# Norming two of three head groups beside the latent heads' stages, the third at the head of the output projection

**Trace summary.** One profiled execution on the slowest core, in us unless ns is written; L12 is line 12 of the kernel. 1 busy time (PEld: TensorE's weight loads), 2 busy tenths in 40 slices (PEclk: granted clock), 3 DMA queues, 4 the chain that ended last, 5 costly groups with the idle time before them and its releaser, 6 DMA issues. The chain is left out here.

```text
span 3317.7 us, 50480 instructions
## 1 busy us (share of the span) xinstructions
PE 2993.8 (90%) x19996; PEld 2799.5 (84%) x19996; DVE 1575.9 (47%) x2735; ACT 992.2 (30%) x2175; POOL 860.9 (26%) x488
## 2 busy tenths in 40 slices
PE   7998877677999999999999998867679999999998
PEld 6997755456999999999899975636479999999998
DVE  3336655734344444444441474657333444444443
ACT  4224535534311111111232253445433111111111
POOL 3112141113422232223331123311143232222230
PEclk9998968788999999999999997788889999999999
DMA  5110100002511111111131101000034111111111
GB/s 182 37 42 22 40 11 18 1 9 63 169 58 38 51 50 38 40 49 43 51 102 47 41 2 40 10 17 1 13 98 149 51 38 51 38 51 38 51 51 53
DMA packets 181248, 161.79 MB, mean 49 GB/s; under 512 B 17236, under 2 KB 168316, under 8 KB 180860
## 3 DMA queue, kind: packets, MB, share of 16 engines
q1 hardware_dynamic: 181116, 160.02, 15.6%
HBM read 129.97 MB, written 30.13 MB: 48 GB/s over the span
## 5 line engine op out<-in xcount | busy, mean ns | idle before, releaser
L1954 PE MATMUL bank_b<-x_hi,fwhi 128*128 128x352 f32 x2112 | 690.1, 327 | 5.3 <-POOL fwlo L1910 5.3
L1954 PE MATMUL bank_b<-x_hi,fwlo 128*128 128x352 f32 x2112 | 688.4, 326 | 0.0
L1954 PE MATMUL bank_b<-x_lo,fwhi 128*128 128x352 f32 x2112 | 686.7, 325 | 0.0
L1910 POOL TENSOR_TENSOR fwlo<-raw,fwhi 128x1024 fp32r<-128x1024 f32 x132 | 321.9, 2439 | 583.3 <-ACT fwhi L2035 569.2
L1954 PEld LDWEIGHTS bank_b<-x_hi,fwhi 128*128 128x128 f32 x2112 | 399.4, 189 | 6.5 <-POOL fwlo L1910 5.9
L1954 PEld LDWEIGHTS bank_b<-x_lo,fwhi 128*128 128x128 f32 x2112 | 401.7, 190 | 0.0
L1954 PEld LDWEIGHTS bank_b<-x_hi,fwlo 128*128 128x128 f32 x2112 | 398.4, 189 | 0.6
L2143 DVE TENSOR_TENSOR fx<-fx,bank_b 128x352 f32<-128x352 f32 x528 | 275.3, 521 | 233.5 <-PE bank_b L1984 233.5
L1984 PE MATMUL bank_b<-fuhi,fwhi 128*128 128x352 f32 x1056 | 344.1, 326 | 10.2 <-DVE fx L2143 5.7
L1984 PE MATMUL bank_b<-fulo,fwhi 128*128 128x352 f32 x1056 | 344.5, 326 | 0.0
L1984 PE MATMUL bank_b<-fuhi,fwlo 128*128 128x352 f32 x1056 | 344.0, 326 | 0.0
(11 more groups left out here) (410 smaller groups left out, 5965.8 us busy)
## 6 DMA issues: line engine op xcount, KB each, us to landing
raw<-in_w_ffn_up SPq DMA_DIRECT2D x88, 512.0 KB, 3.9
raw<-in_w_ffn_down SPq DMA_DIRECT2D x44, 512.0 KB, 3.6
wraw<-in_w_in SPq DMA_DIRECT2D x18, 984.0 KB, 5.4
xs<-x_between SPq DMA_DIRECT2D x16, 528.0 KB, 4.1
x_between<-xs SPq DMA_DIRECT2D x16, 528.0 KB, 2.6
fx<-x_between SPq DMA_DIRECT2D x2, 4224.0 KB, 13.3
raw<-in_w_out SPq DMA_DIRECT2D x16, 512.0 KB, 5.3
x_between<-fx SPq DMA_DIRECT2D x3, 1408.0 KB, 6.3
```

Of the source, the lines that this page charges most:

```text
L1910: pool.tensor_tensor(self.wlo[:, r], self.raw[:, o % 2], self.whi[:, r].bitcast(F32), ALU.subtract)\
L1954: last = pe.matmul(bank[:, first_bank + t, 0:TN], w[:, role, c, :], x[:, c, self.cols(t)], start=(c == 0 and m == 0), stop=(c == DC - 1 an ...
```

**Old kernel.**

| what | value |
|---|---|
| median of 3 runs | 3323.86 us (3323.02 to 3326.49) |
| profiled execution, its own time | 3319.49 us |
| its span in the profile | 3317.7 us |
| TensorE (PE) busy | 2993.8 us, 90% |
| VectorE (DVE) busy | 1575.9 us, 47% |
| ScalarE (ACT) busy | 992.2 us, 30% |
| GpSimd (POOL) busy | 860.9 us, 26% |
| mean granted TensorE clock | 0.935 of full speed |

**Task.**

```python
y = concat([rmsnorm(y_fox, g[:384]), rmsnorm(y_swa, g[384:768]), rmsnorm(y_mla, g[768:])])
x = x + y @ w_out
h = rmsnorm(x, g_norm2)
a, b = split(h @ w_ffn_up)
x = x + (gelu(causal_conv3(a)) * b) @ w_ffn_down
```

**Patch.**

`norm` is gone; `MixedNorm` takes its place in three parts. (1) In `mla_prepare` GpSimd squares and adds the chunks of fox and swa, TensorE sums them over partitions, and ScalarE makes the inverse roots. (2) In mla's prompt attention each step of its loop also norms one of 18 pieces (chunks 0 to 5, three thirds each) in place on VectorE, copies its high part on ScalarE, and subtracts its low part on GpSimd. (3) The mla group is squared, summed, normed and split in `layer_out`, while TensorE multiplies chunks 0 to 5 of the first two weight blocks; chunks 6 and 7 of these follow. The first two weight blocks are loaded and split in mla's sample attention. The clearing of the layer's semaphores moves ahead of mla's prompt attention. Places in SBUF are exchanged: `yT` and later the feed-forward's `xT` lie where the next layer's low part `k.lo` lies, and so the tail of layer 1 writes a third's low part only once that third of `x` is stored, two thirds later than before.

```diff
-def norm(nc, k, xT, hi, lo, vec, gain, tag, groups, also):
...
+class MixedNorm:
+    GROUPS, EARLY = 2, 6
+    PIECES = EARLY * NT
...
+    def pool_squares(self, pool):
+        own = Steps(pool, self.pool_steps, self.steps0)
+        for g, acc in enumerate(self.acc):
+            a, b, c = (self.y[:, 3 * g + n, :] for n in range(3))
+            own.after(pool.tensor_tensor(acc[:, :], a, a, ALU.mult))
+            own.after(pool.tensor_tensor(self.sq[0][:, :], b, b, ALU.mult))
+            own.after(pool.tensor_tensor(self.sq[1][:, :], c, c, ALU.mult))
+            own.after(pool.tensor_tensor(acc[:, :], acc[:, :], self.sq[0][:, :], ALU.add))
+            own.after(pool.tensor_tensor(acc[:, :], acc[:, :], self.sq[1][:, :], ALU.add))
...
+    def vector(self, dve, n):
+        if 0 <= n < self.PIECES:
+            c, at = self.piece(n)
+            v = self.y[:, c, at]
+            dve.scalar_tensor_tensor(v, v, self.gain[:, c:c + 1], self.roots[:, c // 3, at], ALU.mult, ALU.mult)\
+                .then_inc(self.normed, 1)
+
+    def scalar(self, act, n):
+        if 0 <= n < self.PIECES:
+            c, at = self.piece(n)
+            act.wait_ge(self.normed, self.pieces0 + n + 1)
+            act.activation(self.hi[:, c, at], self.y[:, c, at], ACT.Copy).then_inc(self.hi_done, 1)
...
+    def pool_upto(self, pool, upto):
+        for n in range(self.lowered, min(upto, self.PIECES)):
+            c, at = self.piece(n)
+            pool.wait_ge(self.hi_done, self.pieces0 + n + 1)
+            if n:
+                pool.wait_ge(self.lo_done, self.pieces0 + n)
+            pool.tensor_tensor(self.lo[:, c, at], self.y[:, c, at], self.hi[:, c, at].bitcast(F32), ALU.subtract)\
+                .then_inc(self.lo_done, 1)
+            self.lowered = n + 1
...
+    def last_vector(self, dve):
+        for t in range(NT):
+            y = self.y[:, self.EARLY + 1, self.cols(t)]
+            dve.tensor_tensor(self.last_sq[:, 1, self.cols(t)], y, y, ALU.mult).then_inc(self.dve_sq, 1)
+        dve.wait_ge(self.rooted, self.roots0 + 2)
+        for n, t, c in self.last_pieces():
+            v = self.y[:, c, self.cols(t)]
+            dve.scalar_tensor_tensor(v, v, self.gain[:, c:c + 1], self.last_roots[:, self.cols(t)], ALU.mult, ALU.mult)\
+                .then_inc(self.normed, 1)
+        for n, t, c in self.last_pieces():
+            dve.wait_ge(self.hi_done, self.last0 + n + 1)
+            dve.tensor_tensor(self.lo[:, c, self.cols(t)], self.y[:, c, self.cols(t)],
+                              self.hi[:, c, self.cols(t)].bitcast(F32), ALU.subtract).then_inc(self.lo_done, 1)
...
+    def last_sums(self, pe, bank):
+        for t in range(NT):
+            pe.wait_ge(self.pool_steps, self.last_steps0 + t + 1)
+            if t == 2:
+                pe.wait_ge(self.logged, self.last_sums0 + 1)
+            pe.matmul(bank[:, 6 + t % 2, 0:TN], self.k.const[:, C_ONE:C_ONE + P], self.last_sq[:, 0, self.cols(t)],
+                      start=True, stop=True).then_inc(self.summed, 1)
...
 attend_prompt, GpSimd:
                 for n, (j, w) in enumerate(shared):
+                    if beside and j > n:
+                        pool.wait_ge(pool_normed, n)
+                        beside.pool_upto(pool, j - 4)
...
+                if beside:
+                    pool.wait_ge(pool_normed, len(shared))
+                    beside.pool_upto(pool, NU)
 attend_prompt, ends of step m on ScalarE and VectorE:
+                    if beside:
+                        beside.scalar(act, m - 3)
...
+                    if beside:
+                        beside.vector(dve, m - 2)
 attend_sample: SyncE, GpSimd and ScalarE (behind its first unload):
+                if weights:
+                    weights.load_w(sp, 0)
+                    weights.load_w(sp, 1)
...
+                if weights:
+                    weights.low(pool, 0)
+                    weights.low(pool, 1)
...
+                if weights:
+                    weights.high(act, 0)
+                    weights.high(act, 1)
 mla_prepare, GpSimd, end of ScalarE, end of TensorE:
+                pool.wait_ge(zeroed, 4)
+                mixed.pool_squares(pool)
...
+                mixed.scalar_roots(act, psN)
...
+                mixed.sums(pe, psN)
 ProjectOut:
+        early, late = range(mixed.EARLY), range(mixed.EARLY, DC)
+        for m in range(2):
+            pe.wait_ge(self.lo_w[m], 1)
+            for t in range(NT):
+                third(m, t, early)
+            if m == 0:
+                mixed.last_sums(pe, bank)
+        for m in range(2):
+            for t in range(NT):
+                mixed.last_split(pe, t)
+                third(m, t, late).then_inc(self.tile_done[m], 1)
+        for m in range(2, DC):
 Tail:
     def low_part(self, dve, o):
         m, at = self.place(o)
+        if m == 0:
+            dve.wait_ge(self.x_stored[o // DC], 16)
         dve.wait_ge(self.hi_done, o + 1)
+        dve.wait_ge(self.squared, o + 1)
...
     def vector(self, dve, o):
-        if o:
-            self.low_part(dve, o - 1)
-        if o == self.O - 1:
+        if o >= self.BEHIND:
+            self.low_part(dve, o - self.BEHIND)
...
 layer_out, VectorE:
+                    tail.vector_third(dve, 1)
                     front.vector(dve)
+                    tail.vector_third(dve, 2)
 mixers:
+        mla_prepare(nc, k, lay, places, proj, qm, km, vm, mixed)
+        restart(nc, used)
```

More of the change, by code:

```diff
@@ L12 @@
+import itertools
 import math
@@ L149 @@
 class Places:
-    XT, PROJ = 0, 0
-    Y_HI = 33792
-    AX, CB, UHI, ULO = 33792, 42272, 50736, 59184
+    PROJ, Y_HI = 0, 0
+    AX, CB, UHI, ULO = 0, 8480, 16944, 25392
+    F_LO = 33856
     RAW, RSB, SQ, TAIL, TL = 67648, 75840, 80064, 82880, 83232
@@ L160 @@
     HI, LO = 132928, 132928 + 33792
+    XT, Y = LO, LO
     ROW_OF_PROJ = 4 * IN_W
+    CHUNK = 4 * TOK
     def __init__(self, nc, base):
@@ new lines, with __init__, cols, sums @@
+class MixedNorm:
+    GROUPS, EARLY = 2, 6
+    PIECES = EARLY * NT
+    def __init__(self, k, lay, places, yT):
+        self.k, self.y, tag = k, yT, f"_{lay}"
+        self.gain = k.vec[lay][:, V_GM:V_GM + DC]
+        self.hi = places.at("y_hi" + tag, [P, DC, TOK], places.Y_HI, F32R)
+        self.lo = places.at("y_lo" + tag, [P, DC, TOK], places.Y, F32R)
+        row = places.ROW_OF_PROJ
+        self.acc = [places.at(f"yacc{tag}{g}", [P, TOK], g * row) for g in range(self.GROUPS)]
+        self.sq = [places.at(f"ysq{tag}{n}", [P, TOK], (2 + n) * row) for n in range(2)]
+        self.last_sq = places.at("ylsq" + tag, [P, 2, TOK], places.F_LO + self.EARLY * places.CHUNK)
+        self.last_roots = places.at("ylrs" + tag, [P, TOK], places.RSB)
+        sem = k.sems["mix"]
+        (self.pool_steps, self.summed, self.logged, self.rooted, self.normed, self.hi_done, self.lo_done, self.act_sq,
+         self.dve_sq) = (sem[n] for n in ("p", "sum", "ln", "rs", "hf", "hi", "lo", "asq", "dsq"))
+        groups, all_pieces = self.GROUPS, DC * NT
+        self.steps0, self.sums0, self.roots0 = (5 * groups + NT) * lay, (groups + 1) * NT * lay, 2 * lay
+        self.last_steps0, self.last_sums0 = self.steps0 + 5 * groups, self.sums0 + groups * NT
+        self.pieces0, self.last0, self.squares0 = all_pieces * lay, all_pieces * lay + self.PIECES, NT * lay
+    def cols(self, t):
+        return slice(t * TN, (t + 1) * TN)
+    def pool_squares(self, pool):
[7 more added lines that the diff above has]
+            own.after(pool.tensor_tensor(acc[:, :], acc[:, :], self.sq[1][:, :], ALU.add))
+    def sums(self, pe, banks):
+        for n in range(self.GROUPS * NT):
+            g, t = divmod(n, NT)
+            pe.wait_ge(self.pool_steps, self.steps0 + 5 * (g + 1))
+            if n >= 2:
+                pe.wait_ge(self.logged, self.sums0 + n - 1)
+            pe.matmul(banks[:, n % 2, 0:TN], self.k.const[:, C_ONE:C_ONE + P], self.acc[g][:, self.cols(t)],
+                      start=True, stop=True).then_inc(self.summed, 1)
+    def scalar_roots(self, act, banks):
+        for n in range(self.GROUPS * NT):
+            g, t = divmod(n, NT)
+            act.wait_ge(self.summed, self.sums0 + n + 1)
+            act.activation(self.roots[:, g, self.cols(t)], banks[:, n % 2, 0:TN], ACT.Ln, scale=1.0 / (3 * P),
+                           bias=self.k.const[:, C_EPS:C_EPS + 1]).then_inc(self.logged, 1)
+        act.wait_ge(self.logged, self.sums0 + self.GROUPS * NT)
+        act.activation(self.roots[:, :, :], self.roots[:, :, :], ACT.Exp, scale=-0.5).then_inc(self.rooted, 1)
+    def piece(self, n):
+        c, t = divmod(n, NT)
+        return c, self.cols(t)
+    def vector(self, dve, n):
[9 more added lines that the diff above has]
+            act.activation(self.hi[:, c, at], self.y[:, c, at], ACT.Copy).then_inc(self.hi_done, 1)
+    lowered = 0
+    def pool_upto(self, pool, upto):
[7 more added lines that the diff above has]
+            self.lowered = n + 1
+    def last_pieces(self):
```

(188 more changed lines are left out.)

3 lines of the change are left out of this document (1 added, 2 removed).

**After the run.** Faster: a run takes 2.3% less time than it did.

The changed kernel took 3246.05 us (median of 4 runs, 3242.47 to 3254.24) against 3325.16 us before in the same runs: ratio 0.9766, 95% interval 0.9749 to 0.9783, a gain of 79.1 us. The profiled execution took 3242.47 us.

What follows compares the result with a forecast made beforehand. It took the serial stretch before the projection, TensorE nearly idle (52.6 us in layer 1), as the loss: 40 us removable per layer, net 31 after added costs, 62 in two, plus about 5 between layers; 3257 us, range 3238 to 3282.

Steps and rivals of the forecast that it cites:

- The start of the projection behind the sample attention: Before the output projection: of the serial stretch one clearing block of 20 semaphores stays, some 2 us.
- The moved clearing block: Behind the latent preparation: the block clearing about 96 semaphores moves there and costs an estimated 7.7 us again.
- The contention in the preparation: Latent preparation: ten squares and sums on GpSimd, about 2 us each, fit into its 51 us idle; 2 us allowed.
- The pieces in the prompt attention: Latent heads' prompt attention: 18 norm pieces at 0.58 us and GpSimd's subtractions, which hold VectorE up, should cost 5 us.
- The other way round: Attention pipeline breaks, 1.8 us more in each of 24 units; late group stalls projection; ends at 3335 us; slower 0.02.
- The sample stage: Sample attention of the latent heads: the change adds 1 us there.
- The late last group: At the output projection: the last group, normed while TensorE starts on the early chunks, costs 1 us.
- the sums: Before the output projection: three sums and a wait on TensorE stay, about 3 us.
- Between the layers: Down tiles between the layers: VectorE, 34.4 of 40 us busy, loses most low parts there; about 5 us more gained.

**Why the prediction was right, and where its terms missed.**

The forecast was 3257 us, range 3238 to 3282; measured were 3246 us against 3325 before. The direction and the main cause were right, several terms were not.

The main cause: a serial stretch of 52 us in each layer, in which TensorE waited for the clearing of semaphores, the norm and the first weights' split, became 2 us. Of this the norm of two groups beside the latent heads' prompt attention is the largest part: the same 18 norm pieces in a stage of their own, beside nothing, made the kernel 3302.8 us, which takes back 57 of the 79 us; in its trace the two new stages alone are 46 us long. That less and finer work made the gain was not borne out: without the pieces the attention took 87.5 us, with them 88.8 at the same granted clock (0.91). With the overlap at the projection's head undone the kernel took 3269.0 us, and 15 of the 27 us by which its trace is longer lie in the stretch that was edited; with the first weights split there again it took 3261.3 us. The three parts lean on one another and don't add up.

Term by term:

- The start of the projection behind the sample attention, forecast as some 2 us for one clearing block: 2.3 and 2.0 us. Right.
- The moved clearing block, forecast at 7.7 us again behind the latent preparation: 7.35 us (8.75 us between the preparation's last multiply and the attention's first copy, 1.40 before), in layer 2 7.05. Right.
- The contention in the preparation, 2 us allowed: from its first matmul to its last multiply it took 61.2 us instead of 60.6 in layer 1 and 60.7 instead of 62.0 in layer 2. Nothing that stands out from the spread.
- The pieces in the prompt attention, forecast at 5 us a layer: about 1. This step failed. The forecast saw TensorE 39.1 of 40 us busy in one stretch and took about half of what the pieces add on VectorE for lost. Over the whole attention TensorE was busy 79.6 of 89 us and VectorE 55.9; 11.4 us more on VectorE and 19.3 us more on GpSimd went almost wholly into idle time. The attention of layer 1 took 86.8 us before and after, that of layer 2 0.7 us more, though layer 1's at a granted clock of 0.92 and 0.94; at 0.91 both without and with the pieces it was 87.5 and 88.8. One new wait of TensorE is seen, 0.8 us for GpSimd.
- The other way round, that GpSimd's subtractions break the attention's pipeline, 1.8 us more in each of 24 units: it did not come, the whole attention lost about 1 us. The 45 us that this case named don't come out of its own figures, which give 43 us for the units and 40 for the gain at stake.
- The sample stage, 1 us: 25.6 us before and 25.7 after in layer 1, 25.1 and 25.7 in layer 2. 0.6 us at most.
- The late last group, 1 us: it stalls nothing. In its place TensorE waits 2.4 us for the fifth weight block, whose load comes late in the new order (ScalarE waits 5.98 us for that DMA, GpSimd's subtraction follows). With the sums, 2.32 us of the 3 forecast, the projection is 4.9 us longer.
- Between the layers, 5 us: the two traces show 7.2 us up to the input projection's start, where VectorE no longer writes low parts between the adds of the first two thirds and TensorE's waits for these adds, 5.7 us, are gone. 3.8 us are lost again in the input projection, in which the last third's low parts come late: TensorE waits 0.7 us for one, and the granted clock, 1.00 throughout before, was 0.50 for twice 3.4 us. Some 3.5 us net, read from the traces and not tried alone; in layer 2, behind which no layer follows, the stretch from the first feed-forward matmul to the end took 798.4 us in both kernels.
- TensorE's clock had no term. In the projection it was the same before and after (0.98). Elsewhere it moved: 0.94 instead of 0.92 in the prompt attention, 0.99 instead of 1.00 in the input projection. And it is part of what the hiding is worth: behind 23.9 us in which TensorE did nothing, the sample attention took 28.7 instead of 25.7 us in layer 1 (granted clock 0.62 instead of 0.72) and 28.6 instead of 25.7 in layer 2 (0.56 instead of 0.72).

The Trainium skill, "TensorE: Matmul & The Clock Gate", What's actually happening, says that a gate sets the engine's clock by how busy it has been recently; the granted clock in these two stages, 0.62 and 0.56 behind the idle one and 0.72 without it, agrees.

The sum was 31 us a layer and 5 us between them. From the preparation's first matmul to the feed-forward part the profiles show 37.5 us in layer 1 and 38.2 in layer 2, and some 3.5 net between the layers. The 6.5 to 7 us a layer beyond the sum are costs that were set too high: 4 to 5 us for the attention, 1.4 to 3 for the preparation, up to 1 for the sample stage; the projection's wait for its fifth weight block took 1 us back.

**What to carry to other kernels.**

Where one engine stands still between two stages, look for the work of that stretch whose inputs are ready earlier, and put it in small pieces into a stage whose helpers are idle for a third of the time or more; here the idle shares over the whole stage told better than those of its busiest stretch that this costs little. What is ready last (here one group of three) can hide behind the part of the next product that doesn't need it. Then look at the order of loads that the new start changed, and count the waits that come back.

**What the runs showed of the hardware.**

- A multiply of 128x352 on VectorE took 0.57 us alone; with the norm pieces put into a stage of their own, beside GpSimd's subtractions, 18 of them took 19.09 us, and the two engines went in step (18 subtractions in 20.83 us). The Trainium skill, "SBUF — State Buffer", Who interferes with whom, says that a VectorE instruction with two SBUF inputs contends with a GpSimd instruction that reads SBUF, over a pair of ports that one of the two holds exclusively. The trace agrees: one GpSimd subtraction (median 1.02 us) for each of VectorE's multiplies, whose median rose to 1.25 us. In the attention, where the pieces are spread out, 10 of layer 1's 18 multiplies kept their 0.57 us and the others took up to 1.33.
- A stage without TensorE costs more than its length: behind 23.9 us of it the sample attention took 3.0 us more in layer 1 and 2.9 in layer 2, at a lower granted clock.
- A short wait of TensorE can cost more than itself, but did not each time. In and behind waits of 2.66 and 2.75 us for the output projection's fifth weight block the granted clock was at its lower level for about 6.8 us, behind one of 2.30 us for 3.4 us; behind those of 2.29, 2.40 and 2.54 us it stayed at 1.00.
- A block that clears semaphores is not free: 7.35 us for 96 of them in layer 1 and 7.05 in layer 2, the block's barrier included.
